# A hybrid decoder step: expert weights read as four adjacent rows for each partition, in pieces of 16 KB

## The chip, the core and the metric

The kernel runs on one core of a Trainium2 chip. The metric is the device time of one execution in microseconds (us); the number compared is the median of several runs. The profile is one further execution, taken by the hardware profiler. Its engines are TensorE (PE; its loads of the stationary operand are listed apart as PEld), VectorE (DVE), ScalarE (ACT), GpSimd (POOL) and SyncE (SP), which issues most transfers. 16 DMA engines move the data.

## The reference

One decoder layer runs over 256 prompt tokens and 8 x 8 sample tokens, 320 in all, in f32 with a model width D of 1024. After a norm, one projection feeds a convolution branch and a gated DeltaNet branch; both are merged and added to the input. What matters here is the mixture of experts that follows:

```python
h = rms_norm(x, norm2_g)
logits = h @ router_w + router_b                  # router_w (1024, 32)
top_logit, top_idx = lax.top_k(logits, 4)
gate = softmax(top_logit)
# for each expert e, over the tokens that chose it:
gt, up = split(x_e @ w_gate_up[e] + b_gate_up[e]) # w_gate_up (32, 1024, 2048)
act = (clip(up, -7, 7) + 1) * (min(gt, 7) * sigmoid(1.702 * min(gt, 7)))
y_e = act @ w_down[e] + b_down[e]                 # w_down (32, 1024, 1024)
# x + sum over the four experts of gate * y_e, then a final rms_norm
```

Both expert products sum over 1024 features. In what order the features are summed, and which of them sit on which of the 128 partitions, does not change the result as long as weights and activations agree.

## The kernel before

The kernel is written with explicit engine programs and semaphores. Each engine runs its own list of instructions in order and waits on counts that others raise.

The first part (to about 365 us) computes both branches. Then come the merge, the second norm, routing, and the loop over 32 experts, unrolled by two (p is 0 or 1, expert e = 2i + p).

**Weights.** The weights of one expert are 8.39 MB of w_gate_up (1024 rows of 8 KB) and 4.19 MB of w_down (1024 rows of 4 KB). Features are cut into k = 0..7 chunks of 128, and partition p holds row 128 k + p of chunk k. `load_gu` (L351) moves an expert's w_gate_up as four transfers r of two chunks each (2 MB): each partition takes two rows that lie 128 rows apart. `load_dn` (L356) moves w_down as two transfers of four chunks each (2 MB). SBUF has room for w_gate_up of two experts (`gu[0]`, `gu[1]`) and for w_down of one (`dn`). All of these are issued on SyncE's queue in program order. `refill(e, p)` (L385) issues quarter r of w_gate_up for expert e + 2 when TensorE has finished that quarter for expert e (`h_mm`), and w_down for expert e + 1 when TensorE has finished the down product of expert e (`y_mm`). Before the loop, SyncE loads the first two experts' weights; the last quarter of expert 0's w_gate_up waits until the store of delta_s, issued by GpSimd, has landed.

**One expert on TensorE.** `up` (L1041) multiplies up to 64 gathered tokens by w_gate_up, in 64-row halves of the array; it waits for each quarter. `gather` (L1018) collects the next expert's tokens from h2 by a product with a 0/1 matrix. For p = 0, `combine` (L1067) adds the two previous experts' outputs to the tokens. `turn_x` (L1034) transposes the gathered tokens, 128 x 128 at a time in four pieces (j = 0..3); four more transposes (L1128) turn the activations. ScalarE copies them out of PSUM, and `down` (L1056) multiplies by w_down. VectorE and ScalarE compute the activation between.

**The late block.** An expert with more than 64 tokens runs a second, shorter pass of 32 (`late_up`, `late_down`), in which the weights of the expert are used again, so their buffers are released later. In a late block the transposes are ordinary matmuls with the identity, because they have 64 rows.

**Before the loop.** `turn_h2` (L946) transposes the normed tokens h2 (8 pieces for each of three tiles of 128, 128 and 64 tokens) for the router product, `route` (L955), whose weights `rw` are loaded by one transfer (L341). The norm's gain g2 is laid out by the host like the chunks, 8 values for each partition, and multiplied in by VectorE after a transpose.

A transpose on TensorE loads the data as the stationary operand and streams the identity; it takes a slice of 128 adjacent columns of the rows to be turned.

Of the kernel before, what the change touches and what calls it, by code (L numbers as in the profile page):

```python
# [105 lines left out]
def hybrid_step(nc, xT, x_prompt, x_sample, w_main, w_ab, params, consts, conv_state, short_state,  # L106
# [3 lines left out]
    with ExitStack() as ctx:  # L110
# [188 lines left out]
        def over(a, rows, *shape):  # L299
            return a.to_broadcast([rows, *shape])  # L300

        def tok(t):
            return slice(TILES[t][0], TILES[t][0] + TILES[t][1])

# [7 lines left out]
        def _(sp):  # L312
# [25 lines left out]
            w_merge = w_merge_out.rearrange("(k p) n -> p k n", p=P)  # L338
            sp.dma_start(region(2560, 6, D), w_merge[:, 0:6]).then_inc(sem("ld_wm"), 16)
            sp.dma_start(region(11776, 2, D), w_merge[:, 6:8]).then_inc(sem("ld_wm"), 16)  # L340
            sp.dma_start(rw, router_w.rearrange("(k p) n -> p k n", p=P)).then_inc(sem("ld_rw"), 16)  # L341

            for out, name in ((late_ones, "ones"), (late_before, "before"), (late_later, "later"), (fold, "fold")):
                o, w = CON[name]
# [5 lines left out]

            def load_gu(e, p, parts=range(KD // 2)):  # L351
                for r in parts:
                    sp.dma_start(gu[p][:, 2 * r:2 * r + 2], w_gate_up[bass.ds(e, 1), 2 * r * P:2 * (r + 1) * P, :]
                                 .rearrange("o (k p) n -> p (o k) n", p=P)).then_inc(sem(f"ld_gu{p}_{r}"), 16)

            def load_dn(e):  # L356
                for r in range(2):
                    sp.dma_start(dn[:, 4 * r:4 * r + 4], w_down[bass.ds(e, 1), 4 * r * P:4 * (r + 1) * P, :]
                                 .rearrange("o (k p) n -> p (o k) n", p=P)).then_inc(sem(f"ld_dn{r}"), 16)

# [316 lines left out]
        def _(pe):  # L679
# [266 lines left out]
            def turn_h2(t):  # L946

                n = TILES[t][1]
                pe.wait_ge(sem("h2_ready"), t + 1)
                for k in range(KD):  # L950
                    out = ps[:, 4 + k // 4, (k % 4) * P:(k % 4 + 1) * P] if t < 2 else ps[:, 2, k * NS:(k + 1) * NS]
                    i = pe.transpose(out, h2_of(t)[:, k * P:(k + 1) * P], ident[rows(t), rows(t)])
                i.then_inc(sem("h2_mm"), 1)

            def route(t):  # L955
# [13 lines left out]
            turn_h2(0)  # L969
            state(2)  # L970
            merge(1, 1)
            pe.wait_ge(sem("ld_rw"), 112)
            pe.wait_ge(sem("x2_done"), 2)
            route(0)
            merge_samples()
# [58 lines left out]
            def turn_x(slots, ready, done, i):  # L1034

                pe.wait_ge(ready, i)
                for j in range(4):
                    m = turn(ps[:, 3, j * 2 * slots:(j + 1) * 2 * slots], xt[0:2 * slots, j * P:(j + 1) * P])
                m.then_inc(done, 1)

            def up(slots, outs, tokens, s, w, waits, done):  # L1041
# [42 lines left out]
            def late_down(m):  # L1084

                pe.wait_ge(sem("late_act_ready"), m + 1)
                for j in range(4):
                    turn(heads(1, P, 2 * LATE)[:, j], actb[0:2 * LATE, j * P:(j + 1) * P])
                for t in range(NT):
                    x = pe.transpose(ps[0:2 * LATE, 4, tok(t)], pk[rows(t), t], ident[rows(t), rows(t)])  # L1090
                x.then_inc(sem("late_t_mm"), 1)
                down(LATE, None, sem("late_gt_ready"), sem("late_y_mm"), m + 1)
                pe.wait_ge(sem("late_y_ready"), m + 1)
                combine(0, *late_pair, sem("late_c_mm"))

                combine(1, *late_pair, sem("late_c_mm"))
                pe.wait_ge(sem("late_added"), 6 * m + 2)
                combine(2, *late_pair, sem("late_c_mm"))
# [13 lines left out]
            with expert_loop(pe, 0, E // 2) as i:  # L1112
                for p in range(2):
                    e = 2 * i + p
                    pe.wait_ge(sem("xg_ready"), e + 1)
                    pe.wait_ge(sem("sel_ready"), e + 1)
                    up(SLOTS, [ps[SLOTS * (q % 2):SLOTS * (q % 2 + 1), q // 2, :] for q in range(4)], xg[p], sel[p],
                       gu[p], [(sem(f"ld_gu{p}_{r}"), 16 * i + 16) for r in range(4)], sem("h_mm"))
                    gather(SLOTS, sem("p_ready"), sem("x_gathered"), e + 2)
                    if p == 0:  # L1120

                        pe.wait_ge(sem("y_ready"), e + 1)
                        combine(0, *pair, sem("c_mm"))
                        combine(1, *pair, sem("c_mm"))
                    turn_x(SLOTS, sem("xt_ready"), sem("xg_mm"), e + 2)
                    pe.wait_ge(sem("act_ready"), e + 1)
                    for j in range(4):
                        m = pe.transpose(ps[:, 0, j * P:(j + 1) * P], actb[:, j * P:(j + 1) * P], ident)  # L1128
                    if p:

                        for t in range(NT):
                            m = pe.transpose(ps[:, 1, tok(t)], pg[rows(t), t].rearrange("p a s -> p (a s)"),
                                             ident[rows(t), rows(t)])
                    m.then_inc(sem("t_mm"), 1)
                    if p == 0:
                        pe.wait_ge(sem("added"), 6 * i + 2)
                        combine(2, *pair, sem("c_mm"))
                    down_ready = 3 * i + (3 if p else 1)
                    later = pe.value_load(flags[0:1, bass.ds(e * LATER, 1)], min_val=0, max_val=1)
                    with pe.If(later):  # L1140

                        pe.wait_ge(sem("gt_ready"), down_ready)
                        late_up(pe.snap(blocks), p)
                    down(SLOTS, 16 * e + 16, sem("gt_ready"), sem("y_mm"), down_ready)
                    with pe.If(later):
                        late_down(pe.snap(blocks))
                        pe.reg_add(blocks, blocks, 1)
                        more = pe.value_load(flags[0:1, bass.ds(e * LATER + 1, 1)], min_val=0, max_val=1)
                        with pe.If(more):
                            with pe.Fori(1, LATER) as b:  # L1150
                                f = pe.value_load(flags[0:1, bass.ds(e * LATER + b, 1)], min_val=0, max_val=1)
                                with pe.If(f):
                                    m = pe.snap(blocks)
                                    late_up(m, p)
                                    late_down(m)
                                    pe.reg_add(blocks, blocks, 1)
# [9 lines left out]
        def _(dve):  # L1166
# [391 lines left out]
                return iota[r, 0:SLOTS]  # L1558

            place(0, first, SLOTS, sem("p_ready"))  # L1560
            dve.wait_ge(sem("ld_rw"), 112)
            select(0, 0)

            fl3 = flags[0:1].rearrange("p (e b) -> p e b", b=LATER)
# [76 lines left out]
def lay_out(i):  # L1641

    def chunks(a):
        return a.reshape(a.shape[0] // P, P, *a.shape[1:]).swapaxes(0, 1)

    w_in = i["w_in"][0]
    dc, qk, dn = CC * P, QC * P, H * P
    cut = np.cumsum([0, dc, dc, qk, dn, H, H, D, D])
    val, gate, qkv, z, a, b, ga, gb = (w_in[:, s:t] for s, t in zip(cut, cut[1:]))
    main = np.concatenate([gate, val, qkv, z, ga, gb], axis=1)  # L1650
    par = {"g1": chunks(i["norm1_g"][0]), "g2": chunks(i["norm2_g"][0]),
           "dw_w": chunks(i["conv_dw_w"][0].T).reshape(P, -1), "dw_b": chunks(i["conv_dw_b"][0]),
           "ln_g": chunks(i["conv_ln_g"][0]), "ln_b": chunks(i["conv_ln_b"][0]),
           "sc_w": chunks(i["short_conv_w"][0].T).reshape(P, -1), "dn_g": i["delta_norm_g"][0][:, None],
           "a_log": np.broadcast_to(i["a_log"][0], (P, H)), "dt_bias": np.broadcast_to(i["dt_bias"][0], (P, H)),
           "router_b": np.broadcast_to(i["router_b"][0], (P, E))}
    x = np.concatenate([i["x_prompt"].reshape(NP, D), i["x_sample"].reshape(NS, D)])
    return {
        "xT": chunks(x.T), "x_prompt": i["x_prompt"].reshape(NP, D), "x_sample": i["x_sample"].reshape(NS, D),
        "w_main": main.reshape(KD, P, NCH, P).transpose(2, 1, 0, 3),  # L1660
        "w_ab": chunks(np.concatenate([a, b], axis=1)),
        "params": np.concatenate([par[name] for name, _ in PARAMS], axis=1), "consts": constants(),
        "conv_state": chunks(i["state_conv"][0].transpose(2, 0, 1)),
        "short_state": chunks(i["state_short_conv"][0].transpose(2, 0, 1)),
        "state_delta": i["state_delta"][0], "w_conv_out": i["w_conv_out"][0], "w_delta_out": i["w_delta_out"][0],
        "w_merge_out": i["w_merge_out"][0], "router_w": i["router_w"][0], "w_gate_up": i["w_gate_up"][0],
        "b_gate_up": i["b_gate_up"][0], "w_down": i["w_down"][0], "b_down": i["b_down"][0],
        "final_g": i["final_norm_g"],
    }
# [27 lines left out]
```

## Time and profile before

| | |
|---|---|
| runs, median (lowest to highest) | 1460.65 us (1458.07 to 1463.31), 3 runs |
| profiled execution, device time | 1462.18 us |
| its span | 1460.2 us |
| granted TensorE clock, mean | 0.955 of 2.4 GHz |
| PE busy | 1338.6 us (92%) |
| DVE, ACT, POOL busy | 496.9, 217.5, 51.8 us |
| HBM read | 440.47 MB |

Busy time of TensorE counts a matmul from its start to its modelled end, and matmuls overlap; a busy share is an average over stretches with different limits. The device time is that of the whole execution, the span runs from the first to the last instruction in the profile. All times in the profile are counted from the start of the span.

### The profile page before, as it was taken

How to read it: one execution, taken by the hardware profiler on the slowest of the kernel's cores; microseconds unless marked ns; L12 is line 12 of the kernel's file. 1: busy time of each engine (PE TensorE's matmuls, PEld its weight loads, DVE VectorE, ACT ScalarE, POOL GpSimd, SP SyncE). 2: the span in 40 equal slices, each digit the busy share in tenths (PEclk: the TensorE clock that was granted, in tenths of full speed). 3: DMA queues.
4: the chain of work that ended last, by engine and by line, in shares of the span. 5: the costliest groups of instructions: out<-in, count | busy, mean ns of one | idle time of the engine just before them, and what ended most of it. 6: DMA issues, size and time to landing. Idle time of an engine off the chain costs nothing.

```text
span 1460.2 us, 17134 instructions
## 1 busy us (share of the span) xinstructions
PE 1338.6 (92%) x6106; PEld 605.8 (41%) x6107; DVE 496.9 (34%) x1240; ACT 217.5 (15%) x365; POOL 51.8 (4%) x50
## 2 busy tenths in 40 slices
PE   6997996997979899999989999999999999999895
PEld 4774765895443333333333333333333333333332
DVE  2497557334554123222222132132122221222223
ACT  2111253210020101101110111111101111011102
POOL 5302001000000000000000000000000000000000
PEclk9999998988978999999999999999999999999998
DMA  9748312013479999999987999999999999999831
GB/s 226 185 140 82 110 58 58 1 58 131 176 292 400 377 416 419 418 419 416 417 336 295 418 419 419 418 416 418 418 419 417 417 419 418 419 416 417 332 129 36
DMA packets 83065, 445.22 MB, mean 305 GB/s; under 512 B 6400, under 2 KB 7312, under 8 KB 50048
## 3 DMA queue, kind: packets, MB, share of 16 engines
q1 hardware_dynamic: 79600, 435.64, 76.3%
q0 software_dynamic: 2720, 7.13, 1.9%
q10 hardware_dynamic: 720, 2.12, 0.6%
q8 instruction: 17, 0.28, 0.1%
q14 instruction: 8, 0.07, 0.0%
HBM read 440.47 MB, written 4.39 MB: 305 GB/s over the span
## 4 chain that ended last, share of the span: by engine, by line
PE 71%; DMA 21%; DVE 4%; ACT 2%; issue 1%; SPq 0%; ACTq 0%; DVEq 0%
PE ps L1049 20%; DMA arena<-in_w_down 19%; PE ps L1063 16%; PE ps L705 10%; PE ps L1023 4%; PE ps L1070 4%; PE ps L924 2%; DMA arena<-in_w_main 2%; PE ps L811 1%; PE ps L917 1%; PE ps L844 1%; PE ps L863 1%; PE ps L835 1%; PE ps L1031 1%; PE ps L847 1%
## 5 line engine op out<-in xcount | busy, mean ns | idle before, releaser
L1049 PE MATMUL ps<-arena 128*64 128x512 f32 (+1 forms) x2176 | 464.0, 600 | 0.0
L1063 PE MATMUL ps<-arena 128*64 128x512 f32 (+1 forms) x1088 | 256.2, 624 | 29.2 <-DMA arena<-in_w_down 17.6
L1049 PEld LDWEIGHTS ps<-arena 128*64 128x64 f32 (+1 forms) x2176 | 154.4, 137 | 290.6 <-issue 285.3
L1527 DVE TENSOR_SCALAR arena<-ps 128x512 f32<-128x512 f32 (+1 forms) x34 | 23.5, 692 | 645.4 <-PE ps L1049 645.4
L705 PE MATMUL ps<-arena 128*128 128x320 f32 x576 | 160.6, 442 | 15.8 <-DMA arena<-in_w_main 10.2
L1063 PEld LDWEIGHTS ps<-arena 128*64 128x64 f32 (+1 forms) x1088 | 77.8, 142 | 191.7 <-issue 162.0
L705 PEld LDWEIGHTS ps<-arena 128*128 128x128 f32 x576 | 111.8, 195 | 64.3 <-issue 19.9
L1023 PE MATMUL ps<-arena 128*64 128x512 f32 (+3 forms) x420 | 103.2, 609 | 6.7 <-DVE arena L1504 6.7
L1542 DVE TENSOR_TENSOR arena<-arena,ps 128x512 f32<-128x512 f32 (+1 forms) x114 | 73.0, 681 | 57.4 <-PE ps L1070 56.8
L1070 PE MATMUL ps<-arena 128*128 128x512 f32 (+3 forms) x228 | 87.4, 610 | 3.8 <-ACT arena L656 1.4
L643 ACT ACTIVATE arena<-arena 128x512 f32<-128x512 f32 x32 | 20.2, 630 | 441.0 <-DVE arena L1527 441.0
L1023 PEld LDWEIGHTS ps<-arena 128*64 128x64 f32 (+3 forms) x420 | 27.0, 135 | 76.7 <-issue 68.0
L655 ACT ACTIVATE arena<-ps 64x512 f32<-64x512 f32 x32 | 18.9, 591 | 255.6 <-PE ps L1063 255.6
L1212 DVE SCALAR_TENSOR_TENSOR arena<-arena 128x256 f32<-128x256 f32 x120 | 56.9, 474 | 0.0
L1070 PEld LDWEIGHTS ps<-arena 128*128 128x128 f32 (+3 forms) x228 | 29.5, 170 | 50.0 <-issue 43.4
L1522 DVE TENSOR_TENSOR arena<-ps,arena 128x256 f32<-128x256 f32 (+1 forms) x70 | 25.9, 412 | 40.3 <-PE ps L1031 30.7
L1215 DVE SCALAR_TENSOR_TENSOR arena<-arena 128x64 f32<-128x64 f32 x120 | 32.8, 273 | 0.0
L648 ACT ACTIVATE arena<-ps 128x512 f32<-128x512 f32 x32 | 19.2, 599 | 88.2 <-PE ps L1128 62.5
L1031 PE MATMUL ps<-arena 128*128 128x128 f32 x132 | 21.2, 284 | 11.2 <-ACT arena L646 11.2
L1510 DVE TENSOR_SCALAR arena<-arena 128x64 f32<-128x64 f32 (+3 forms) x108 | 30.4, 310 | 0.6
L1031 PEld LDWEIGHTS ps<-arena 128*128 128x128 f32 x132 | 15.4, 143 | 35.3 <-ACT arena L646 25.3
L924 PE MATMUL ps<-arena 128*128 128x512 f32 x64 | 28.5, 598 | 1.3 <-DVE arena L1377 1.3
(288 smaller groups left out, 982.2 us busy)
## 6 DMA issues: line engine op xcount, KB each, us to landing
arena<-in_w_gate_up SPq DMA_DIRECT2D x128, 2048.0 KB, 24.0
arena<-in_w_down SPq DMA_DIRECT2D x64, 2048.0 KB, 20.4
arena<-in_w_main SPq DMA_DIRECT2D x40, 512.0 KB, 4.2
arena<-in_w_merge_out SPq DMA_DIRECT2D x1, 3072.0 KB, 10.2
arena<-in_w_conv_out POOLq DMA_DIRECT2D x1, 2048.0 KB, 16.3
arena<-in_w_delta_out SPq DMA_DIRECT2D x1, 2048.0 KB, 7.9
out_delta_s<-arena POOLq DMA_DIRECT2D x1, 2048.0 KB, 19.6
arena<-in_xT SPq DMA_DIRECT2D x1, 1280.0 KB, 6.9
```

What stands on the lines that cost most here:

```text
L705: i = pe.matmul(ps[:, j, 0:N], wring[:, j, k], hT[:, k], start=(k == 0), stop=(k == KD - 1))
L924: i = pe.matmul(ps[0:P, 2 * t + c, :], mixed[:, k, tok(t)], wm[k][:, c * 512:(c + 1) * 512], start=(k == 0), stop=(k == KD - 1))
L1023: m = pe.matmul(ps[slots * c:slots * (c + 1), 3, :], pk[rows(t), t, 0:slots], h2_of(t)[:, c * 512:(c + 1) * 512], start=(t == 0), stop=(t ...
L1031: return pe.transpose(out, rows_in, ident)
L1049: m = pe.matmul(outs[q], tokens[:, k % 4, k // 4], w[:, k, q * 512:(q + 1) * 512], start=False, stop=(k == KD - 1))
L1063: m = pe.matmul(ps[slots * c:slots * (c + 1), 2, :], actT[:, k % 4, a:a + slots], dn[:, k, c * 512:(c + 1) * 512], start=(k == 0), stop=(k ...
L1070: m = pe.matmul(combined(t, c), g(c)[:, tok(t)], y(c), start=True, stop=True)
L1212: stt(out=cacc[:, j, 0:NP], in0=cext[:, j, bass.ds(w, NP)], scalar=dw_w[:, j, bass.ds(w, 1)], in1=cacc[:, j, 0:NP], op0=ALU.mult, op1=ALU. ...
L1215: stt(out=seqs(cacc[:, j]), in0=cext_s[:, j, :, bass.ds(w, TS)], scalar=dw_w[:, j, bass.ds(w, 1)], in1=seqs(cacc[:, j]), op0=ALU.mult, op1 ...
L1510: ts(out(t), iot(rows(t)), pos[rows(t), t, bass.ds(e, 1)], gates[rows(t), t, bass.ds(e, 1)], ALU.is_equal, ALU.mult)
L1522: i = tt(out[:, :, c], src[:, :, c], over(g[:, :, c].unsqueeze(2), P, 4, slots), ALU.mult)
L1542: tt(part, part, combined(t, c), ALU.add).then_inc(done, 1)
```

## The change

Each partition p takes four adjacent rows of a half of the features: in half c, chunk j of partition p is row 512 c + 4 p + j (k = 4 c + j). Four rows of w_down lie side by side in memory (16 KB), and so do two rows of w_gate_up (16 KB); a quarter of w_gate_up is now rows j = 0, 1 or j = 2, 3 of each partition's four. The router's weights are laid out in the same way and loaded in two transfers instead of one (runs of 512 bytes instead of 128), so the count that is waited for rises from 112 to 128. The host permutes g2. For the activations to agree, each transpose of h2, of the gathered tokens and of the activations takes every fourth column of a half: `spread(a, k)` is the 128 columns j, j + 4, j + 8, ... of half k // 4, with j = k % 4. Number, size, order and waits of the expert transfers stay as they are, and so do shapes and number of the transposes.

```diff
+        def spread(a, k):
+
+            return a[:, (k // 4) * 512:(k // 4 + 1) * 512].rearrange("r (p j) -> r p j", j=4)[:, :, k % 4]
...
-            sp.dma_start(rw, router_w.rearrange("(k p) n -> p k n", p=P)).then_inc(sem("ld_rw"), 16)
+            for c in range(2):
+                sp.dma_start(rw[:, 4 * c:4 * c + 4], router_w[c * 512:(c + 1) * 512].rearrange(
+                    "(p j) n -> p j n", j=4)).then_inc(sem("ld_rw"), 16)
...
             def load_gu(e, p, parts=range(KD // 2)):
                 for r in parts:
-                    sp.dma_start(gu[p][:, 2 * r:2 * r + 2], w_gate_up[bass.ds(e, 1), 2 * r * P:2 * (r + 1) * P, :]
-                                 .rearrange("o (k p) n -> p (o k) n", p=P)).then_inc(sem(f"ld_gu{p}_{r}"), 16)
+                    c, j = r // 2, 2 * (r % 2)
+                    rows_of_half = w_gate_up[bass.ds(e, 1), c * 512:(c + 1) * 512, :].rearrange("o (p j) n -> p (o j) n", j=4)
+                    sp.dma_start(gu[p][:, 2 * r:2 * r + 2], rows_of_half[:, j:j + 2]).then_inc(sem(f"ld_gu{p}_{r}"), 16)
 
             def load_dn(e):
                 for r in range(2):
-                    sp.dma_start(dn[:, 4 * r:4 * r + 4], w_down[bass.ds(e, 1), 4 * r * P:4 * (r + 1) * P, :]
-                                 .rearrange("o (k p) n -> p (o k) n", p=P)).then_inc(sem(f"ld_dn{r}"), 16)
+                    sp.dma_start(dn[:, 4 * r:4 * r + 4], w_down[bass.ds(e, 1), r * 512:(r + 1) * 512, :]
+                                 .rearrange("o (p j) n -> p (o j) n", j=4)).then_inc(sem(f"ld_dn{r}"), 16)
...
-                    i = pe.transpose(out, h2_of(t)[:, k * P:(k + 1) * P], ident[rows(t), rows(t)])
+                    i = pe.transpose(out, spread(h2_of(t), k), ident[rows(t), rows(t)])
...
-            pe.wait_ge(sem("ld_rw"), 112)
+            pe.wait_ge(sem("ld_rw"), 128)
...
-                    m = turn(ps[:, 3, j * 2 * slots:(j + 1) * 2 * slots], xt[0:2 * slots, j * P:(j + 1) * P])
+                    m = turn(ps[:, 3, j * 2 * slots:(j + 1) * 2 * slots], spread(xt[0:2 * slots], j))
...
-                    turn(heads(1, P, 2 * LATE)[:, j], actb[0:2 * LATE, j * P:(j + 1) * P])
+                    turn(heads(1, P, 2 * LATE)[:, j], spread(actb[0:2 * LATE], j))
...
-                        m = pe.transpose(ps[:, 0, j * P:(j + 1) * P], actb[:, j * P:(j + 1) * P], ident)
+                        m = pe.transpose(ps[:, 0, j * P:(j + 1) * P], spread(actb, j), ident)
...
-            dve.wait_ge(sem("ld_rw"), 112)
+            dve.wait_ge(sem("ld_rw"), 128)
...
-    par = {"g1": chunks(i["norm1_g"][0]), "g2": chunks(i["norm2_g"][0]),
+    par = {"g1": chunks(i["norm1_g"][0]), "g2": i["norm2_g"][0].reshape(2, P, 4).transpose(1, 0, 2).reshape(P, KD),
```

## Rows read from the trace of the kernel before

**Rows 1.** the page: DMA share in tenths and GB/s in 40 slices of the span.

```profile
DMA  9748312013479999999987999999999999999831
GB/s 226 185 140 82 110 58 58 1 58 131 176 292 400 377 416 419 418 419 416 417 336 295 418 419 419 418 416 418 418 419 417 417 419 418 419 416 417 332 129 36
```

**Rows 2.** the chain that ended last: start us, us, what, instructions.

```profile
400.82 1.70 PE ps L958 x16
...
444.56 15.87 PE ps L1049 x56
...
562.45 13.73 PE ps L1049 x64
...
619.01 13.73 PE ps L1049 x64
...
726.34 9.89 PE ps L1063 x32
736.67 13.73 PE ps L1049 x64
...
796.60 13.73 PE ps L1049 x64
...
1104.40 8.79 PE ps L1063 x32
...
1164.65 8.81 PE ps L1063 x32
...
1324.57 20.75 DMA arena<-in_w_down
1345.36 8.78 PE ps L1063 x32
1354.58 13.73 PE ps L1049 x64
```

**Rows 3.** SyncE's timeline: start us, us, line, DMA issues.

```profile
339.58 0.47 SPq L341 DMA_DIRECT2D arena<-in_router_w  x1
...
476.15 0.94 SPq L358 DMA_DIRECT2D arena<-in_w_down  x2
...
775.60 2.26 SPq L353 DMA_DIRECT2D arena<-in_w_gate_up  x4
```

**Rows 4.** busy time by engine in one stretch, granted clock, DMA share, GB/s.

```profile
777.00:1345.30 568.30, 539.72 (x2467) 190.04 (x2463) 137.28 (x314) 73.38 (x117) 0.00 (x0) 0.98 1.02 417
```

**Rows 5.** transfers in flight, 1140 to 1157.5 and 1129.5 to 1137.5 us.

```profile
DMA packets 951, 7.40 MB, mean 423 GB/s; under 512 B 48, under 2 KB 48, under 8 KB 48
...
DMA packets 815, 3.27 MB, mean 409 GB/s; under 512 B 16, under 2 KB 16, under 8 KB 815
```

**Rows 6.** the page: packets by size; instruction queues (packets, MB, share).

```profile
DMA packets 83065, 445.22 MB, mean 305 GB/s; under 512 B 6400, under 2 KB 7312, under 8 KB 50048
...
q8 instruction: 17, 0.28, 0.1%
q14 instruction: 8, 0.07, 0.0%
```

**Rows 7.** groups by form, PE and PEld: busy us, mean ns, idle before.

```profile
L952 PE MATMUL ps<-arena 64*128 64x64 f32 x8 | 1.1, 318 | 0.0
...
L1128 PEld LDWEIGHTS ps<-arena 128*128 128x128 f32 x128 | 15.0, 141 | 0.0
...
L1001 PEld LDWEIGHTS ps<-arena 128*128 128x128 f32 x2 | 0.5, 333 | 0.0
```

**Rows 8.** timeline of TensorE in expert 3.

```profile
552.81 0.60 PE L1128 MATMUL ps<-arena 128*128 128x128 f32 x4
...
553.25 0.58 PE L1132 MATMUL ps<-arena 128*128 128x128 f32 x3
```

**Rows 9.** transfers, 410 to 434 us, and the router weights' issue to landing.

```profile
DMA packets 1917, 8.90 MB, mean 371 GB/s; under 512 B 63, under 2 KB 63, under 8 KB 1599
...
arena<-in_router_w SPq DMA_DIRECT2D x1, 128.0 KB, 12.5
```

## Prediction

> **What bounds the kernel now.** I read the page first, then the chain, then the transfers. The 40 slices [rows 1] show a first third in which the DMA engines are mostly idle, and from slice 15 on a plateau at 416 to 419 GB/s with the DMA share at 9: the loop over the 32 experts streams its weights without a pause, except in slices 21 and 22 and at the end. Two places break the plateau, because experts 10 and 30 have more than 64 tokens and run a late block; TensorE is then long behind, all weight buffers are full, and the DMA engines have nothing to do.
>
> The chain [rows 2] shows two regimes. Where the weights are there, two experts take 619.01 - 562.45 = 56.56 us of TensorE, 28.3 us each. Where TensorE has run out of prefetched weights, two experts take 1164.65 - 1104.40 = 60.25 us, 30.1 us each, and the chain runs through the transfer of w_down. So transfers need 30.1 us an expert and TensorE 28.3.
>
> From this come three stretches. **Stretch 1**, experts 0 to 9: TensorE starts with full buffers and waits only at its end. Expert 4 starts at 562.45 and expert 10 at 736.67; three pairs at 56.56 would put it at 732.1. So only 4.5 us of waiting lie there. **Stretch 2**, from the first transfer after the late block of expert 10 (775.60, [rows 3]) to the last half of expert 29's w_down (1345.36, where the chain leaves the DMA): the transfers run at 417 GB/s without a gap [rows 4]. TensorE would need 9 x 56.56 = 509 us from the start of expert 11 (796.60) to that of expert 30 (1354.58) and takes 558; 49 us are waits, and work at a lower clock after them. **The tail**, experts 30 and 31 with the second late block, is TensorE's again.
>
> **The change, part by part.**
>
> *Larger pieces.* Two stretches [rows 5] show the transfers in flight while only w_gate_up (pieces of 8 KB: 7.40 MB in some 900 data packets) or only w_down (4 KB: 3.27 MB in some 800) is moved: 423 and 409 GB/s. One of 16 engines thus takes 8192 x 16 / 423 = 309.9 ns for 8 KB and 160.2 ns for 4 KB; each further 4 KB costs 149.7 ns, and about 10 ns are per piece. A piece of 16 KB then takes 309.9 + 2 x 149.7 = 609 ns, which is 430 GB/s. This is an estimate from those two rows, the only ones with nothing else in flight. Per expert: 8.39 MB of w_gate_up go from 19.83 to 19.49 us, 4.19 MB of w_down from 10.26 to 9.75; 0.85 us less.
>
> That the pieces are merged to 16 KB at all is read from the packet counts [rows 6]: 83065 - 50048 = 33017 packets have 8 KB or more. w_gate_up gives 128 x 256 = 32768, the three b_gate_up loads 96, instruction fetches 17 + 8, and 128 are left: the xT load, whose 10 KB a partition are eight adjacent runs in the program. So adjacent runs become one packet, above 8 KB too.
>
> In stretch 2, 19 w_gate_up and 19 w_down (of experts 12 to 30 and 11 to 29) lie between the restart and the end of the DMA's hold; 19 x 30.09 = 572 us against 569.8 in the trace, so the sum is sound. It gains 19 x 0.85 = 16.1 us. In stretch 1, from 476.15 [rows 3] to 726.34, 8 w_gate_up and 9 w_down are moved: 8 x 0.34 + 9 x 0.51 = 7.3 us less, but only the 4.5 us of waiting can be given back. Together 20.6 us.
>
> *The transposes.* Their data operand now takes every fourth element, 16 bytes apart. The data is the operand that is loaded as weights (the h2 transpose of 64 rows [rows 7] has 64 x 128 loaded and 64 x 64, the identity, streamed). No load in this trace is strided, so the cost is bounded. Its lower end is nothing. Four transposes [rows 8] take 553.25 - 552.81 = 0.44 us, 110 ns each for 128 columns loaded and 128 streamed, so some 55 ns for the load. A 128-column load [rows 7] takes 141 ns in the transposes and 333 ns in the slowest group, at the lower clock; the difference, 192 ns, is my upper end. I take a doubled load, +55 ns: every word is read alone where four adjacent ones were read before, and between nothing and 192 it is nearer to what the load itself takes.
> How many of these loads lie on the path: 24 for h2 before routing (TensorE is continuous on the chain there) and 4 for the first gather; 8 in each of experts 0 to 9; 8 in expert 10 and 8 in its late block before its weights are released (a late transpose is a matmul of two instructions, each with its load); then none in stretch 2, where the DMA covers them; 8 + 16 + 8 in experts 30 and 31. That is 28 + 80 + 16 + 32 = 156, and 156 x 0.055 = 8.6 us. The cover in stretch 2: 18 x 8 x 0.055 = 7.9 us more TensorE work against 49 - 16 = 33 us of waiting that stay; it is gone only above 0.23 us a load.
>
> *Router weights.* One load with runs of 128 bytes becomes two with runs of 512, a second issue of 0.5 us on SyncE's queue and 16 more to wait for. The load is issued at 339.58 [rows 3] and landed 12.5 us later [rows 9]; TensorE comes to routing at 400.82. Some 48 us of cover: nothing. The permuted g2 has the same shape: nothing.
>
> *What shares the engines.* The last quarter of expert 0's w_gate_up is issued when the store of delta_s has landed, and the store runs beside SyncE's larger packets and may get fewer turns. From 410 to 434 the engines moved 8.90 MB [rows 9]; of w_down 0, w_gate_up 1, the store and that quarter (16.8 MB) 7.9 MB were left, 18.6 us at 423 GB/s, so it lands near 452.6, and TensorE needs it at 444.56 + 0.75 x 15.87 = 456.5. Bytes taken from the store go to the queue ahead of the quarter, so the end moves little: nothing, with 4 us of cover.
>
> **The sum.** -4.5 - 16.1 + 8.6 = -12.0 us. On the profiled execution, 1460.2 us of span and 2.0 around it, that is 1450.2. That execution is 1.5 us above the median of 1460.65, so I forecast 1449.
>
> **Rivals.**
> 1. *The strided load costs nothing.* The sum is -20.6: 1440. For it: 55 ns of a load may hide in the 141 ns that each takes in all. Against: the transposes are back to back at 110 ns, so a longer load has little to hide in.
> 2. *16 KB goes no faster than 8 KB.* Both weights at 423 GB/s: 0.34 us an expert, all from w_down. Stretch 2 gains 6.5; in stretch 1 TensorE's own 80 loads (4.4 us) eat the 4.5; the other 76 loads cost 4.2. -6.5 - 0.1 + 4.2 = -2.4: 1458, no measurable change. For it: 423 GB/s may already be a ceiling. Against: 4 KB to 8 KB still brought 3.4%.
> 3. *The strided load becomes the bound* (the other side). -20.6 + 156 x its price: 132 ns is where nothing is gained, 160 ns where it is slower by 0.3%, and at 192 ns the sum is +9.4: 1470. For it: one line for each word, and expert 10's late block starts later with all of stretch 2 behind it. Against: 160 ns is three times what a load's columns take now.
> 4. *The pieces are not merged or go no faster at all* (the new w_gate_up reads half of each 32 KB). No gain, 1.5 + 0.4 in stretch 1, 0.9 + 1.8 behind: +4.6, 1465. The packet counts [rows 6] speak against it.
>
> **Chances.** The forecast 0.43, rival 1 0.15, rival 2 0.15, rival 3 0.17, rival 4 0.10. About 0.3%, 4.4 us, is what this kernel's measurement tells from no change. Faster takes the forecast and rival 1, 0.58; rival 3 is slower in 0.13 and same in 0.04, rival 4 in 0.07 and 0.03; so same 0.22, slower 0.20. The forecast's own range, with 25 to 90 ns a load, is 1444 to 1454. The range from rival 1 to rival 4, 1439 to 1466, leaves out most of rival 3.
>
> **What would show it.** Packets of under 8 KB fall from 50048 to about 16500. In stretch 2 the rate stands at 427 to 430 GB/s in both phases alike, and two experts of the DMA-bound chain take 58.5 us. Four transposes take 0.66 us instead of 0.44. TensorE still waits for w_down before expert 30. If the rate stays at 417 to 423, the pieces are the wrong step; if a pair of TensorE-bound experts takes over 59 us instead of 57.4, the price of the load is.

## The result, and the profile after

The changed kernel takes 1452.02 us (median of 8 runs, 1450.97 to 1454.17) against 1460.44 us (1457.59 to 1467.39, 8 runs) of the kernel before on the same chip. The ratio is 0.994, with a 95% interval of 0.9926 to 0.9953: 0.6% faster, clear of no change. The forecast was 1449, a gain of 12 us, with a range of 1444 to 1454; measured are 8.4. The profiled execution has a span of 1448.7 us.

The page after, in the lines that answer to [rows 1] and [rows 6]:

```profile
DMA  9758312013479999999976999999999999999631
GB/s 227 186 143 77 117 59 58 1 59 135 175 311 386 400 397 429 430 428 428 428 304 261 418 428 430 430 428 428 428 430 430 428 428 428 430 430 428 270 130 36
DMA packets 41354, 445.23 MB, mean 307 GB/s; under 512 B 5392, under 2 KB 6560, under 8 KB 16528
```

The plateau has risen from 416 to 419 to 428 to 430 GB/s, and packets under 8 KB fell from 50048 to 16528: both kinds of expert weights now travel in pieces of 16 KB. Two more transfer rows of the changed kernel belong here. In the stretch that answers to [rows 4], from the first transfer after expert 10's late block to the last w_down that TensorE waits for, the rate in 40 slices and the mean are (775 to 1334.7 us)

```profile
GB/s 424 431 422 404 431 423 430 427 429 431 429 431 429 425 426 427 431 429 431 431 429 425 426 427 431 429 431 431 427 425 426 429 430 430 431 430 425 429 425 430
DMA packets 16430, 239.31 MB, mean 428 GB/s; under 512 B 1824, under 2 KB 1824, under 8 KB 1824
```

Before, the two kinds ran at 423 and 409 [rows 5]; that alternation is gone. In windows of 8 us from 900 to 1300 us, the rate runs from 408 to 425 GB/s in the trace before and from 426 to 436 in the trace after.

The chain of the changed kernel (start, us, what; L1056 is up, L1070 down, as L1049 and L1063 were), answering to [rows 2]:

```profile
560.36 13.73 PE ps L1056 x64
...
617.14 13.73 PE ps L1056 x64
...
732.16 13.73 PE ps L1056 x64
...
795.23 13.73 PE ps L1056 x64
...
1139.12 13.73 PE ps L1056 x64
...
1195.91 13.73 PE ps L1056 x64
...
1215.81 8.60 PE ps L1070 x32
...
1311.62 23.11 DMA arena<-in_w_down
1334.77 3.65 PE ps L1070 x16
1338.86 13.74 PE ps L1056 x64
```

Two TensorE-bound experts take 617.14 - 560.36 = 56.78 us, 0.22 more than before. Such pairs now fill most of the kernel: 1139.12 to 1195.91 is one too, in a place where the kernel before waited for w_down in every expert. In the expert loop the DMA is on this chain from 1311.62 to 1334.77 only. At 1215.81 a down product takes 8.60 us instead of 7.09, though its weights are there: the granted clock is at its lower level, 1.2 GHz, in part of it. Such a stretch of low clock is called a spell below. SyncE's timeline, to answer [rows 3], and TensorE's waits in the whole span (who waited for whom, us, times, longest), after and, last, before:

```profile
471.49 0.86 SPq L365 DMA_DIRECT2D arena<-in_w_down  x2
...
773.24 2.09 SPq L361 DMA_DIRECT2D arena<-in_w_gate_up  x4
```

```profile
PE ps L1070 <- ACT arena L657: 17.5, 16, 1.1
...
PE ps L1070 <- DMA arena<-in_w_down: 0.2, 1, 0.2
```

```profile
PE ps L1063 <- DMA arena<-in_w_down: 17.6, 11, 2.3
```

In this trace TensorE waited 0.2 us for w_down in all; before, its down product waited for it eleven times, 17.6 us.

The same two traces by stretch, from the first up product of experts 0, 10, 11 and 30 in TensorE's timeline (us):

| | before | after | change |
|---|---|---|---|
| start to expert 0 | 444.4 | 439.6 | -4.7 |
| expert 0 to expert 10 | 292.2 | 292.4 | +0.2 |
| expert 10 to expert 11, with a late block | 59.9 | 63.1 | +3.2 |
| expert 11 to expert 30 | 558.0 | 543.7 | -14.3 |
| expert 30 to the end, with a late block | 105.8 | 110.0 | +4.2 |

The first row is no effect of the change: but for the h2 transposes and the router's load, the code there is the same, and in twelve other traces of this study expert 0 starts anywhere from 438.5 to 443.5 us. Executions of one kernel differ by several us for this reason, and the medians say more than a pair of traces. From expert 0 to the end, this trace and the second one of each kernel (below) take 1015.9 and 1016.2 us before and 1009.0 and 1008.9 after: 7 us less, where the interval of the ratio allows 6.9 to 10.8.

The transposes, to answer [rows 8] and [rows 7], in TensorE's timeline of expert 3 (the groups of four start at 550.09 and 550.67, the unchanged three at 551.15), and the weight loads by form (busy us, mean ns, idle before):

```profile
550.09 0.75 PE L1038 MATMUL ps<-arena 128*128 128x128 f32 x4 [0.70 <-ACT arena L653]
550.67 0.65 PE L1135 MATMUL ps<-arena 128*128 128x128 f32 x4
551.15 0.59 PE L1139 MATMUL ps<-arena 128*128 128x128 f32 x3
```

```profile
L1135 PEld LDWEIGHTS ps<-arena 128*128 128x128 f32 x128 | 18.3, 211 | 0.0
...
L1039 PEld LDWEIGHTS ps<-arena 64*128 64x128 f32 x32 | 7.8, 324 | 4.8 <-ACT arena L629 3.2 <-issue 1.6
```

A strided 128-column load lasts 211 ns instead of 141. Yet the eight transposes take 551.15 - 550.09 = 1.06 us; with adjacent columns they take 0.93 (553.84 less 552.91 in the trace with permuting copies, below). That is some 15 ns each on the path (16 from these rows, 14 from the 0.22 us of two experts). The rest does not show there: one load follows the other every 130 ns or so, so loads of 211 ns overlap with the work before them. In the late blocks they gain less from that. There each transpose is two ordinary matmuls with a load each (L1039), which this row of the kernel before shows with adjacent columns:

```profile
L1032 PEld LDWEIGHTS ps<-arena 64*128 64x128 f32 x32 | 3.9, 187 | 4.8 <-ACT arena L622 3.2 <-issue 1.6
```

187 ns became 324, and a group of four takes 2.1 us instead of 1.1: 125 ns for each load.

### The profile page after: what moved, and what is told of

It is laid out like the page before. It is cut to its first block, busy times and chain, and to the rows that moved or that the text cites. A ratio compares the mean times of both kernels' runs of the same rounds, so it can differ in the third digit from the quotient of the medians.

```text
span 1448.7 us, 17135 instructions
## 1 busy us (share of the span) xinstructions
PE 1339.8 (92%) x6106; PEld 614.9 (42%) x6107; DVE 497.3 (34%) x1240; ACT 217.4 (15%) x365; POOL 51.8 (4%) x50
## 2 busy tenths in 40 slices
DMA packets 41354, 445.23 MB, mean 307 GB/s; under 512 B 5392, under 2 KB 6560, under 8 KB 16528
## 4 chain that ended last, share of the span: by engine, by line
PE 88%; DVE 4%; DMA 3%; ACT 2%; issue 1%; ACTq 0%; DVEq 0%; SPq 0%
PE ps L1056 31%; PE ps L1070 17%; PE ps L712 10%; PE ps L1030 7%; PE ps L1077 5%; PE ps L931 2%; DMA arena<-in_w_down 2%; DMA arena<-in_w_main 1%; PE ps L1038 1%; PE ps L818 1%; PE ps L924 1%; PE ps L1051 1%; PE ps L1135 1%; PE ps L851 1%; PE ps L842 1%
## 5 line engine op out<-in xcount | busy, mean ns | idle before, releaser
L1056 PE MATMUL ps<-arena 128*64 128x512 f32 (+1 forms) x2176 | 466.8, 604 | 0.0
L1056 PEld LDWEIGHTS ps<-arena 128*64 128x64 f32 (+1 forms) x2176 | 156.2, 137 | 291.6 <-issue 286.4
L1070 PE MATMUL ps<-arena 128*64 128x512 f32 (+1 forms) x1088 | 248.2, 610 | 19.3 <-ACT arena L657 17.5
L1070 PEld LDWEIGHTS ps<-arena 128*64 128x64 f32 (+1 forms) x1088 | 77.5, 139 | 174.2 <-issue 171.2
L712 PEld LDWEIGHTS ps<-arena 128*128 128x128 f32 x576 | 111.6, 194 | 61.5 <-issue 16.0
L1038 PEld LDWEIGHTS ps<-arena 128*128 128x128 f32 x132 | 19.9, 207 | 34.3 <-ACT arena L653 25.3
## 6 DMA issues: line engine op xcount, KB each, us to landing
out_delta_s<-arena POOLq DMA_DIRECT2D x1, 2048.0 KB, 29.9
```

The source lines that it names most:

```text
L712: i = pe.matmul(ps[:, j, 0:N], wring[:, j, k], hT[:, k], start=(k == 0), stop=(k == KD - 1))
L1038: return pe.transpose(out, rows_in, ident)
L1056: m = pe.matmul(outs[q], tokens[:, k % 4, k // 4], w[:, k, q * 512:(q + 1) * 512], start=False, stop=(k == KD - 1))
L1070: m = pe.matmul(ps[slots * c:slots * (c + 1), 2, :], actT[:, k % 4, a:a + slots], dn[:, k, c * 512:(c + 1) * 512], start=(k == 0), stop=(k ...
```

## The experiments

Times are medians, with the ratio to the kernel before on the same chip and its 95% interval.

**The pieces alone.**

```diff
-                    m = turn(ps[:, 3, ...], spread(xt[0:2 * slots], j))
+                    m = turn(ps[:, 3, ...], xt[0:2 * slots, j * P:(j + 1) * P])
...
-                        m = pe.transpose(ps[:, 0, j * P:(j + 1) * P], spread(actb, j), ident)
+                        m = pe.transpose(ps[:, 0, j * P:(j + 1) * P], actb[:, j * P:(j + 1) * P], ident)
```

> The changed kernel, but the transposes inside the expert loop and in the late blocks take adjacent columns again; the h2 transposes, and so routing, stay as changed. Its expert products pair weights with the wrong features; amounts of work and routing are those of the changed kernel. Theory A (the strided loads ate the missing gain: 14 ns for each load, some 125 ns for each in a late block, and spells at the lower clock in odd experts that follow from them): the odd experts run at full clock again, TensorE-bound pairs take 56.56 us, and the sum is the transfers' alone, -4.5 in experts 0 to 9 and -16 after expert 10: about 1440 us. Theory B (the spells at the lower clock come with the faster transfers, not with the strides): only the loads' own price comes back, some 2 us and 4 us in the late blocks: about 1446 us, with the spells still there.

Measured: 1449.97 us, 0.9931 (0.9910 to 0.9952), where the full change has 0.994. Theory A misses by 10 us, theory B by 4. Five odd experts that wait for no weights (3, 5, 19, 21, 23) show a spell at the lower clock, so the strides do not make the spells. The intervals do not tell this run from the full change.

**The strides alone.**

```diff
-                    sp.dma_start(gu[p][:, 2 * r:2 * r + 2], rows_of_half[:, j:j + 2])...
+                    sp.dma_start(gu[p][:, 2 * r:2 * r + 2], w_gate_up[bass.ds(e, 1), 2 * r * P:2 * (r + 1) * P, :]
+                                 .rearrange("o (k p) n -> p (o k) n", p=P)).then_inc(sem(f"ld_gu{p}_{r}"), 16)
...
+                    sp.dma_start(dn[:, 4 * r:4 * r + 4], w_down[bass.ds(e, 1), 4 * r * P:4 * (r + 1) * P, :]
+                                 .rearrange("o (k p) n -> p (o k) n", p=P)).then_inc(sem(f"ld_dn{r}"), 16)
```

> The changed kernel with the two expert transfers as before (8 KB and 4 KB pieces, rows 128 apart); transposes, router weights and g2 as changed. Its expert products pair weights with the wrong features. Theory A: TensorE-bound pairs take 56.8 us, the spells at the lower clock appear in odd experts 1 to 9 and 11 to 17, and the strides cost 1 us in experts 0 to 9 plus 1.5 us for each spell there, 2 us in the first late block and 3 us in experts 30 and 31, while the wait for w_down hides the rest: about 1466 us. Theory B: no spell at the lower clock in a TensorE-bound expert, about 1464 us or less.

Measured: 1466.85 us, 1.0053 (1.0033 to 1.0073). The time is theory A's. Spells come in experts 3 and 19, which wait for no weights, with the old transfers: theory B falls as well. The strides by themselves cost 0.5%, above all in the two late blocks: 62.3 us from expert 10 to 11 and 111.2 from 30 to the end, against 59.9 and 105.8.

**Only w_down in 16 KB.**

```diff
+                    sp.dma_start(dn[:, 4 * r:4 * r + 4], w_down[bass.ds(e, 1), r * 512:(r + 1) * 512, :]
+                                 .rearrange("o (p j) n -> p (o j) n", j=4)).then_inc(sem(f"ld_dn{r}"), 16)
...
+                        m = pe.transpose(ps[:, 0, j * P:(j + 1) * P], spread(actb, j), ident)
```

> The kernel before with w_down alone in four adjacent rows (pieces of 16 KB); w_gate_up, router weights and g2 as before, and only the transposes of the activations strided: half of the strided loads. The whole result is computed. From the rates, w_down gives 0.51 us an expert: -4.5 in experts 0 to 9, -9.7 after expert 10. Theory A: half of the loads and of their late-block price stay, some 3 us, and fewer spells: about 1449 us, no slower than the full change although w_gate_up has its old pieces. Theory B: the spells are as many as the DMA rate allows, fewer than in the full change in any case; about 1452 us.

Measured: 1458.75 us, 0.9983 (0.9967 to 1.0000), a miss for both. Its runs fall between 1451 and 1462 us. The trace has six spells in odd experts without a wait for weights, two of them in experts 7 and 9, so that expert 0 to expert 10 takes 293.3 us, 1.2 more than before; expert 11 to 30 takes 550.0, 8 less. The two stretches with a late block take 62.8 and 108.7 us, 2.9 more each, and use up most of the gain.

**Permuting copies.** The order is made where values leave PSUM in any case, and all transposes in the loop read adjacent columns.

```diff
+        def by_j(a):
+
+            return a.rearrange("r (p j) -> r j p", j=4)
+
+        def of_j(a):
+
+            return a.rearrange("r (j p) -> r j p", j=4)
...
-                    act.activation(xt, ps[:, 3, :], ACT.Copy).then_inc(sem("xt_ready"), 1)
+                    act.activation(of_j(xt), by_j(ps[:, 3, :]), ACT.Copy).then_inc(sem("xt_ready"), 1)
...
-                ts(tmp[0:n], gate, LIMIT, None, ALU.min).then_inc(clamped, 1)
+                ts(of_j(tmp[0:n]), by_j(gate), LIMIT, None, ALU.min).then_inc(clamped, 1)
```

> The changed kernel, with the columns put into order by the copies out of PSUM that are there anyway: ScalarE's copy of the gathered tokens and VectorE's two clamps read every fourth column and write adjacent ones, and TensorE's transposes in the loop take adjacent columns. The whole result is computed. If the strided reads of PSUM cost ScalarE and VectorE nothing, it has the time of the kernel with the pieces alone: theory A about 1440 us, theory B about 1446 us. Rival C: a strided read out of PSUM is slower; each of the five such operations lies on the way to the activations' transpose in odd experts, so with a price of 0.2 us each some 0.5 us an odd expert is lost on TensorE's path: about 1448 us under A.

Measured: 1450.10 us, 0.9934 (0.9914 to 0.9953). The copies cost nothing (0.60 us for ScalarE's, 0.69 for VectorE's clamps, as before), so rival C falls, but neither 1440 nor 1446 is reached, and the intervals do not tell this kernel from the one with strided loads.

**The kernel before once more**, with no edit.

> The kernel before once more, for a second trace. Theory C (spells at the lower clock of 1.4 to 1.8 us, after the idle time of odd experts, come in any version and in other experts each time; they cost only where TensorE is the bound): of the eight odd experts 1 to 7 and 11 to 17 that wait for no weights, up to three show one, and the span hardly moves, because the later wait for w_down takes them up. Theory D (they belong to the changed transfers or the strides): none in these eight, as in the first trace.

The second trace has spells in experts 3, 5 and 7. The chain around expert 3 (L1049 up, L1063 down):

```profile
530.97 13.73 PE ps L1049 x64
...
550.74 8.71 PE ps L1063 x32
559.88 13.73 PE ps L1049 x64
```

The down product of 8.71 us here took 7.09 in the first trace. Expert 0 to expert 10 takes 292.35 us, as in the first trace (292.2): there it was the wait for w_down that took the same time. Theory D falls.

**The changed kernel once more**, with no edit.

> The changed kernel once more, for a second trace. Theory C: spells in other odd experts than 7, 15, 17 and 25, between two and six of them, each moving all that follows by 1.5 us. Theory D: the same experts again, since nothing else differs.

The one run took 1454.25 us. Spells are in experts 9 and 25, and expert 31's up product is 1.3 us longer. In the first trace they were in 7, 15, 17 and 25: only 25 is in both, so theory D falls and theory C holds in the main. TensorE also waits longer for w_down here, in experts 27 and 29:

```profile
PE ps L1070 <- DMA arena<-in_w_down: 5.3, 4, 1.6
```

What precedes a spell is seen best in the first trace of the changed kernel, expert 7 (busy us of PE, PEld, DVE, ACT and POOL with their counts, granted clock, DMA share and rate, in steps of 2 us):

```profile
661.00:663.00 2.00, 1.96 (x10) 0.26 (x6) 1.94 (x5) 0.63 (x1) 0.00 (x0) 1.00 0.96 410
663.00:665.00 2.00, 1.34 (x10) 1.21 (x10) 1.44 (x4) 0.60 (x1) 0.00 (x0) 1.00 0.94 401
665.00:667.00 2.00, 0.91 (x5) 0.44 (x5) 0.98 (x5) 0.93 (x2) 0.00 (x0) 0.73 1.02 434
667.00:669.00 2.00, 2.00 (x6) 0.49 (x4) 0.09 (x1) 0.00 (x0) 0.00 (x0) 0.50 1.08 459
669.00:671.00 2.00, 2.00 (x12) 0.77 (x10) 0.00 (x0) 0.00 (x0) 0.00 (x0) 0.91 0.96 410
```

TensorE is fully busy until 661, then 1.96, 1.34 and 0.91 of 2 us, while it waits for ScalarE's copies; the granted clock falls to 0.73 in one step and 0.50, the 1.2 GHz level, in the next, in which TensorE is busy all the time, and comes back in the step after (0.91). Every odd expert that waits for no weights has the same idle time (0.7 and 1.1 us in TensorE's waits above); only some have the spell.

**Fewer bytes**, with strided and with adjacent columns. For expert 0, `whole` is true.

```diff
-                    sp.dma_start(dn[:, 4 * r:4 * r + 4], ...)
+                    some = 4 if whole or r == 0 else 1
+                    sp.dma_start(dn[:, 4 * r:4 * r + some], ...[:, 0:some])
```

> The changed kernel, but after expert 0 the second half of each w_down moves one of its four rows for each partition (11.0 MB an expert instead of 12.6); the rest of the buffer keeps old weights, so expert products are not the reference's. Transfers then need 25.7 us an expert, less than TensorE. Theory C (TensorE bounds the changed kernel nearly everywhere): only the last wait for w_down goes, some 1 us, and the time stays at 1450. Theory E (the transfers, 29.4 us an expert, still bound it from expert 11 on, as the prediction had it): TensorE's own pace of 28.4 us comes through, 19 x 1 us = 18 us less, 1434.

> The same with adjacent columns in the transposes of the loop and the late blocks, so that nothing but the strided loads differs and no transfer covers them. 240 loads outside of late blocks at 14.4 ns and 32 in late blocks at some 125 ns: 3.5 + 4.0 = 7.5 us less than with strides, 1443 under theory C, if the loads cost what the traces show. If a load costs the forecast 55 ns outside of late blocks too, 17 us less.

Measured: 1451.80 us with strides, 0.9936 (0.9908 to 0.9963), and 1447.49 with adjacent columns, 0.9897 (0.9867 to 0.9928). With an eighth of the bytes gone the time stays where it was: theory C holds, theory E falls. The strided loads cost 4.3 us where nothing covers them, with some 3 us of uncertainty from 5 and 4 runs: at or below the 7.5 expected, and far from 17. With strides the spells come in experts 7, 15, 17 and 25, the same four as in the first trace of the changed kernel, whose work on TensorE is the same; so where they come is not chance alone.

**Half of up**, with old and new pieces.

```diff
-                    for q in range(4):
+                    for q in range(2):
                         m = pe.matmul(outs[q], tokens[:, k % 4, k // 4], w[:, k, q * 512:(q + 1) * 512], ...)
```

> The kernel before with half of the up product left out (its products with the weights for the second 1024 columns; the bias stays), so the expert results are not the reference's. All transfers stay. TensorE then needs some 21.5 us an expert and the transfers 30.0: every expert waits for weights, and the time is that of the transfers: some 30.0 us an expert outside of the two late blocks, about 1450 us.

> The changed kernel with the same half left out, against the run before this: the price of the pieces with nothing of TensorE in the way, strides covered. By the two rates that the prediction used, 0.85 us an expert, some 28 experts: 24 us less than with the old pieces. By what the trace after the change shows between the restart and the last w_down, 29.4 against 30.0 us, 0.62 us an expert: 17 us less.

Measured: 1442.88 us with the old pieces and 1423.08 with the new, 0.9873 (0.9853 to 0.9893) and 0.9744 (0.9729 to 0.9759): 19.8 us from the pieces, between the two expectations. The transfers of the long DMA-bound stretch, 476 us of the one and 454 us of the other:

```profile
DMA packets 33769, 198.83 MB, mean 418 GB/s; under 512 B 1520, under 2 KB 1520, under 8 KB 17476
```

```profile
DMA packets 13357, 194.52 MB, mean 428 GB/s; under 512 B 1485, under 2 KB 1485, under 8 KB 1485
```

198.83 MB / 476 us = 417.7 GB/s and 194.52 / 454 = 428.5: an expert's 12.58 MB take 30.1 and 29.4 us, 0.75 less.

**The idle time of odd experts filled.** On top of the permuting copies, the transposes of the gate weights go ahead of the tokens'.

```diff
+                    if p:
+                        pe.wait_ge(sem("clamped"), 2 * e + 2)
+                        pe.wait_ge(sem("y_ready"), e + 1)
+                        for t in range(NT):
+                            m = pe.transpose(ps[:, 2, tok(t)], pg[rows(t), t]...)
+                        m.then_inc(sem("t_mm"), 1)
                     turn_x(SLOTS, sem("xt_ready"), sem("xg_mm"), e + 2)
```

> The kernel with permuting copies, and the idle time of odd experts filled: TensorE's three transposes of the gate weights move ahead of the gathered tokens' transpose, into PSUM bank 2, while ScalarE still copies the tokens; ScalarE copies them out before the activations instead of after. The whole result is computed. Theory C: the gap between up and down in odd experts falls from 6.0 to some 5.1 us, 0.9 us in each of 16; in experts 1 to 9 this goes as far as the transfers let it, -3 us, after expert 10 the transfers bound it again, and with a shorter idle time there are fewer spells at the lower clock: about 1445 us, 4 to 6 us less than with permuting copies alone. If the transfers bind everywhere in any case, no change: 1450.

Measured: 1438.20 us, 0.9843 (0.9830 to 0.9856), more than expected and the fastest version of the study. TensorE in expert 3, first with permuting copies alone (gather, tokens, activations, gate weights, down), then with the idle time filled (gather, gate weights, tokens, activations, down):

```profile
549.32 2.89 PE L1038 MATMUL ps<-arena 128*64 128x512 f32 x12
552.91 0.66 PE L1046 MATMUL ps<-arena 128*128 128x128 f32 x4 [0.70 <-ACT arena L661]
553.40 0.60 PE L1143 MATMUL ps<-arena 128*128 128x128 f32 x4
553.84 0.59 PE L1147 MATMUL ps<-arena 128*128 128x128 f32 x3
555.52 1.07 PE L1078 MATMUL ps<-arena 128*64 128x512 f32 x3 [1.09 <-ACT arena L665]
```

```profile
546.46 2.89 PE L1039 MATMUL ps<-arena 128*64 128x512 f32 x12
549.29 0.64 PE L1145 MATMUL ps<-arena 128*128 128x128 f32 x3
550.05 0.66 PE L1047 MATMUL ps<-arena 128*128 128x128 f32 x4
550.55 0.60 PE L1151 MATMUL ps<-arena 128*128 128x128 f32 x4
551.91 1.51 PE L1079 MATMUL ps<-arena 128*64 128x512 f32 x6 [0.77 <-ACT arena L666]
```

From the start of the gather to the down product 6.20 us became 5.45, and the gap before tokens and activations is no longer empty. None of the experts 1 to 7 and 11 to 17 has a spell. Expert 0 to expert 10 takes 284.3 us instead of 289.8, expert 10 to 11 60.0 instead of 61.7, expert 11 to 30 takes 544.4 us instead of 544.7: there the transfers are the bound again. The two traces differ by 7.9 us, the medians by 11.9; the trace with permuting copies is of the fastest of its runs (1447.3 us), and the rest of the difference lies in executions without a trace.

One trace without spells would prove little, as the first trace of the kernel before has none in such experts either. But in the ten traces with the idle time as it was and the whole up product, 33 of 131 odd experts that wait for no weights show one; with the idle time filled, here and in the next experiment, none of 16 does.

**The same with the old pieces.** The kernel before, with the edit above and nothing of the pieces or the copies.

```diff
+                    if p:
+                        pe.wait_ge(sem("clamped"), 2 * e + 2)
+                        pe.wait_ge(sem("y_ready"), e + 1)
...
```

> The kernel before, with its pieces of 8 and 4 KB and adjacent columns, and only the idle time of odd experts filled as in the filled-lull run. The whole result is computed. If, with the old pieces, the transfers (30.1 us an expert) are the bound, a faster TensorE gains next to nothing: the wait for w_down before expert 10 grows and takes the place of the lower-clock spells, stretch 2 keeps its 570 us from the restart, and only expert 31 is 0.8 us shorter: about 1458 us. If the two gains simply add (12 us between permuting copies with and without the filled idle time), 1448.

Measured: 1457.88 us, 0.9995 (0.9983 to 1.0007): no change, as expected if the transfers are the bound. TensorE's waits for w_down from 440 to 1400 us, with new and with old pieces:

```profile
PE ps L1079 <- DMA arena<-in_w_down: 12.4, 8, 2.1
```

```profile
PE ps L1064 <- DMA arena<-in_w_down: 27.5, 16, 2.7
```

Filling the idle time gains nothing with the old pieces, the new pieces gain 0.6 to 0.7% without it, and together they gain 1.6%.

## Why the prediction was right, and where its steps were off

**The pieces.** The runs are merged, the rate rises, and the size was close: 428 GB/s where 430 were worked out, 0.75 us an expert where 0.85 were, shown with TensorE out of the way. The base of 423 and 409 was right (30.09 us an expert worked out, 30.1 measured); the rate carried on to 16 KB was a little too good. Rivals 2 and 4 are out. By an estimate from the rule of the Trainium skill on small descriptors (DMA: Bandwidth & Descriptors, Why small descriptors are slow), three cycles for a packet, it would have been 0.29 us, less than half of the 0.75 measured.

**The cover in stretch 2, the step that failed.** The prediction had TensorE at "9 x 56.56 = 509 us from the start of expert 11 (796.60) to that of expert 30 (1354.58)". That is 19 experts, nine and a half pairs: 537 us. Only 21 us of the 558 were waits, or work at a lower clock after them, not 49 (in the whole trace before, the waits for w_down themselves are 17.6 us), and after the transfers' gain of 14 to 16 us some 5 to 7 were left, not "33 us of waiting that stay". The strided loads and three spells at the lower clock use these up. The changed kernel waits 0.2 us for w_down in one trace and 5.3 in the other, and taking an eighth of the bytes away gains nothing. So stretch 2, from the restart to expert 30, gave back 13.4 us (from 578.8 to 565.5) and not 16.1. The sign that was named, that TensorE still waits for w_down before expert 30, was nearly gone in the first trace and small in the second.

**The loads.** 15 ns each in a transpose, not 55; four transposes take 0.48 to 0.58 us instead of the 0.66 foretold. In the late blocks it is 125 ns, and the prediction had one price for both. Over the prediction's 132 loads outside of late blocks and 24 in them this is 2.0 + 3.0 = 5.0 us instead of 8.6. With no transfer as cover all 240 + 32 loads of the loop count, 7.5 us by these prices, and 4.3, give or take 3, are measured. The rule on lines of 16 bytes (the Trainium skill, SBUF — State Buffer, Door 1: The DMA port swizzle) agrees with the trace, a strided load lasting 211 ns instead of 141, but the same note calls a stride of up to four f32 free, so the page alone did not settle the lower end; nor could it tell how much of a longer load another instruction hides. Rivals 1 and 3 are out: the loads cost something, and TensorE's bound in stretch 2 comes from its own pace.

**The 4.5 us of waiting in stretch 1.** They were not won. In the second trace of the kernel before, three spells fill the same time, and in the changed kernel two (expert 7, and an up product of 15.4 us instead of 13.7 in expert 2) with the loads' 1.2 us make 292.4 out of 292.2. That the foretold total for stretch 1 came out is luck: it was -0.1 us, 4.5 won against 80 x 0.055 = 4.4 for the loads, and measured is +0.2, with cheaper loads and with spells that the prediction did not have. A wait that is seen in one trace can be the room in which something else, not seen in that trace, happens in the next.

**The tail and the first late block.** Foretold were +0.9 and +1.8 us; the trace has +2.2 (to the restart, 41.1 instead of 38.9 us) and +4.2, of which 1 us and 2 us are the late transposes. The rest comes with a lower clock in late products (the late up product of expert 10 takes 9.54 us against 8.43, the late down product of expert 30 8.78 against 7.08). In the first late block that is not the strides': with adjacent columns and the new pieces, expert 10 to 11 takes 61.6 to 61.7 us in three traces, against 59.9 before.

**What costs nothing** did: the router's load, g2, and the store beside the larger packets. The store took longer, as was thought possible, 29.9 us instead of 19.6 (29.8 to 30.9 in eight traces with both kinds in 16 KB, 23.3 with w_down alone, 19.4 to 19.8 in five with the old pieces):

```profile
out_delta_s<-arena POOLq DMA_DIRECT2D x1, 2048.0 KB, 29.9
```

The up product of expert 0, which needs what is loaded after it, still takes 16.1 us.

What stays open is why some idle times of odd experts are followed by a spell at the lower clock and others of the same length are not. It is not told by the experiments, which show only that neither the strides nor the new pieces are needed for one.

## What to carry to other kernels

Where transfers and TensorE need nearly the same for one step (30.1 and 28.3 us here), a gain on one side is worth only the distance to the other: count the steps of the stretch twice before the wait is called cover. Then look for what the other side loses in its own idle times: pieces of 16 KB alone gave 0.6%, filling TensorE's idle time alone nothing, both together 1.6%. A reordering is cheapest where a copy is made anyway; views in the copies out of PSUM cost no time, while strided loads for transposes cost 0.5% with the old pieces and 4.3 us, 0.3%, where no transfer hid them.

## Not expected of the hardware

A strided weight load of 128 f32 columns costs 70 ns in its own duration and only 15 ns on the path in a chain of transposes, but 137 ns and 125 ns when the transpose is written as a matmul of two instructions. And the granted clock fell to 0.50, from 2.4 to 1.2 GHz, around the start of a down product, after TensorE had waited only 0.7 and 1.1 us among the transposes ahead of it; these spells cost 1.4 to 1.7 us each and come in zero to six of the odd experts of a trace that wait for no weights (33 of 131 in ten traces). With one wait of 0.8 us left of the two, none of 16 had one in two traces.
